# RWKV keys and output: low ranks and key preparation in one stage, inverse roots taken on packed sums and spread by TensorE

## The chip, the cores and the metric

The kernel runs on one core of one Trainium2 chip. The metric is the device time of one execution in microseconds (us), and a kernel's figure is the median over its runs. PE is TensorE (PEld its weight loads), DVE is VectorE, ACT is ScalarE, POOL is GpSimd and SP is SyncE, which here issues DMAs.

## The reference, cut to what matters

The program is a chain of layers over 256 context and 256 latent tokens of width 1024, in fp32. The change concerns the second layer's mixer, an RWKV-7 block with 16 heads of 64. `h` is the layer's input after its norm, and `shifted` holds each token's neighbour.

```python
def rwkv_project(h, shifted, mu, w_rkv, w0, w1, w2, a0, a1, a2, g1, g2, kvec):
    xx = shifted - h
    xr, xw, xk, xv, xa, xg = (h + xx * mu[i] for i in range(6))
    ...
    lw = jnp.einsum("zblr,zrd->zbld", jnp.tanh(jnp.einsum("bld,zdr->zblr", xw, w1)), w2) + w0[:, None, None, :]
    decay = jnp.exp(-jnp.exp(-jax.nn.softplus(-lw.astype(jnp.float32)) - 0.5))
    a = jax.nn.sigmoid(a0 + (xa @ a1) @ a2)
    g = jax.nn.sigmoid(xg @ g1) @ g2
    kk = to_heads(k * kvec[0], RW_HEADS).astype(jnp.float32)
    kk = kk / jnp.maximum(jnp.sqrt(jnp.sum(kk * kk, axis=-1, keepdims=True)), 1e-12)
    k = k * (1 + (a - 1) * kvec[1])
...
def rwkv_out(y, p, kvec, lnx, w_o):
    y = head_layernorm(from_heads(y), lnx[0], lnx[1], RW_HEADS, r.dtype)
    bonus = jnp.sum((r * k * kvec[2]).reshape(bn, L, RW_HEADS, RW_HEAD), axis=-1, keepdims=True) * v.reshape(bn, L, RW_HEADS, RW_HEAD)
    return ((y + bonus.reshape(bn, L, D)) * g) @ w_o
```

Two places divide by a root: each key vector of 64 by its length, and each head's centred output by its standard deviation. Both are one number per head and token.

## The kernel before, in words

Activations lie transposed: partition and chunk `n` (`DC` = 8 chunks of `P` = 128) give the channel, columns are the tokens, `TT` = 512 of them or, for the latent half alone, `LAT` = 256. A chunk holds two heads, 64 partitions each. `core.bank(i)` is PSUM bank i, 128 x 512 fp32. An fp32 matmul shows as two records in the trace.

The program is a sequence of stages. Each is a `core.engines_block()` with one instruction stream written by hand for each engine; streams meet through counters (`x.count(ins)` raises one, `wait_ge(x.sem, x.at(n))` waits for it), and a barrier ends the stage. So nothing of a stage starts before the one ahead has ended on every engine. Within a stage the order of an engine's work is the order of the code. `Chain.ended` (L221) makes DVE wait for its own instruction to have written its result before it goes on.

`rwkv_project` (L1875) makes r, k and v, and then calls `rwkv_low_rank_stage` (L1821) three times: for a (rank 64), for the two decays (2 x 64) and for the gate's hidden values (rank 128, latent tokens only). In each, SP loads the weights, DVE mixes the eight chunks into `rw.kk` (L1871), PE projects them down (L1850), ACT applies the function (L1863), PE projects up chunk by chunk into four banks in turn (L1858) and ACT takes each with a sigmoid and a bias (L1885, L1889).

The key block (L1894 to L1935) follows as a fourth program. Per chunk: DVE scales k into `rw.kk` (L1921), ACT squares (L1905), PE multiplies with `head_ones`, a block matrix of ones that both sums over each head and spreads the sum over its 64 partitions (L1915), ACT takes the root of the full 128 x 512 (L1909); DVE does the two running sums of the decays (L1926, L1927), the blend of k (L1928, L1929), the maximum, the reciprocal and two products (L1932 to L1935). The scan stage (`rwkv_scan_stage`) comes next, and then `rwkv_out_stage` (L2276): gate matmuls, means, squares, sums, a root per chunk (L2325), and for each chunk six chained DVE instructions, the reciprocal first (L2340 to L2346). The matmul with `w_o` follows.

Of the kernel before, what the change touches and what calls it, by code (L numbers as in the profile page):

```python
# [25 lines left out]
P = 128  # L26
D = 1024
# [1793 lines left out]
def rwkv_low_rank_stage(core, st, rw, mu, w1_parts, rank, func, w2, parts, store, tokens, keep=None):  # L1821

    nc = core.nc
    T = tokens.stop - tokens.start
    with ExitStack() as ctx, core.engines_block() as block:
        w1s = core.sb("w1s", [P, DC, rank], ctx=ctx)
        w2s = None if keep else core.sb("w2s", [rank, D], ctx=ctx)
        hidden = keep or core.sb("hidden", [rank, T], ctx=ctx)
        loaded, mixed, hid, hid_done, out, taken = (core.counter("low_" + n) for n in ("loaded", "mixed", "hidden", "hidden_done", "out", "taken"))

        @block.sync
        def _(sp):
            each = rank // len(w1_parts)
            for i, w in enumerate(w1_parts):
                loaded.count(sp.dma_start(w1s[:, :, i * each:(i + 1) * each], w.rearrange("(k p) r -> p k r", p=P)), 16)
            if not keep:
                loaded.count(sp.dma_start(w2s[:], w2), 16)

        @block.vector
        def _(dve):  # L1840
            for k in range(DC):
                ins = rwkv_mix(core, st, rw, mu, tokens, k)
            mixed.count(ins)

        @block.tensor
        def _(pe):
            pe.wait_ge(mixed.sem, mixed.at(1))
            pe.wait_ge(loaded.sem, loaded.at(loaded.n))
            for k in range(DC):
                ins = nc.tensor.matmul(core.bank(0)[0:rank, 0:T], w1s[:, k], rw.kk[:, k, tokens], start=k == 0, stop=k == DC - 1)  # L1850
            hid.count(ins)
            pe.wait_ge(hid_done.sem, hid_done.at(1))
            for i, rows in enumerate(parts):
                for n in range(DC):
                    m = i * DC + n
                    if m >= 4:
                        pe.wait_ge(taken.sem, taken.at(m - 3))
                    out.count(nc.tensor.matmul(core.bank(4 + m % 4)[:, 0:T], w2s[rows, n * P:(n + 1) * P], hidden[rows], start=True, stop=True))  # L1858

        @block.scalar  # L1860
        def _(act):
            act.wait_ge(hid.sem, hid.at(1))
            hid_done.count(nc.scalar.activation(hidden[:], core.bank(0)[0:rank, 0:T], func))  # L1863
            for m in range(len(parts) * DC):
                act.wait_ge(out.sem, out.at(m + 1))
                taken.count(store(m // DC, m % DC, core.bank(4 + m % 4)[:, 0:T]))


# [6 lines left out]
def rwkv_project(core, st, rw, scope):  # L1875
# [4 lines left out]
    for i, (mu, dst, tokens) in enumerate(((0, rw.r, lat), (2, rw.k, all_), (3, rw.v, all_))):  # L1880
# [3 lines left out]
    rwkv_low_rank_stage(core, st, rw, 4, [A["rw_a1"][0]], 64, ACT.Copy, A["rw_a2"][0], [slice(0, 64)],  # L1884
                        lambda i, n, bank: nc.scalar.activation(rw.b[:, n], bank, ACT.Sigmoid, bias=st.V("rw_a0", n)), all_)  # L1885

    rwkv_low_rank_stage(core, st, rw, 1, [A["rw_w1"][0, 0], A["rw_w1"][0, 1]], 128, ACT.Tanh, A["rw_w2"][0].rearrange("z r d -> (z r) d"),
# [3 lines left out]


    with ExitStack() as ctx, core.engines_block() as block:
        square = core.sb("square", [P, 2, TT], ctx=ctx)  # L1894
        norm = core.sb("norm", [P, 2, TT], ctx=ctx)
        blend = core.sb("blend", [P, TT], ctx=ctx)
        rest = core.sb("rest", [P, DC], ctx=ctx)
# [1490 lines left out]
```

## Time and profile before

| | |
|---|---|
| median of 3 runs | 4298.67 us (4285.52 to 4303.33) |
| the profiled execution | 4288.41 us, its span 4286.7 us |
| mean granted PE clock | 0.882 |
| PE, DVE, ACT, POOL busy | 3474.8, 2634.5, 1446.4, 1134.8 us |
| three low-rank calls and key block | 1262.79 to 1400.00 us |
| scan stage, PE at work | about 1410 to 1741 us |
| output stage | about 1742 to 1795 us |

Times in the trace count from the span's start. A row of the timeline gives start, duration, engine, line, operation, the names it writes and reads, how many, and in brackets the idle time before it and what ended that. A row of stretches gives, for each span of time, its length and then the busy time of PE, PEld, DVE, ACT and POOL with the number of instructions, the granted clock as a share of 2.4 GHz, the DMA engines' busy share and the rate. A row of the costliest groups ends with busy time, mean ns of one, and idle time before them.

### The profile page before, as it was taken

What the parts mean: (1) busy time and instruction counts of PE and PEld (TensorE: products, weight loads), DVE (VectorE), ACT (ScalarE), POOL (GpSimd) and SP (SyncE); (2) the same over time, 40 slices, a digit from 0 to 9 for tenths busy, and PEclk for the clock granted to TensorE, in tenths of its full rate; (3) what the DMA queues carried; (4) which work ended last, traced back from release to release, by engine and by line L of the source; (5) the groups of instructions that cost most, each with busy time, mean ns of one, the idle gap of its engine ahead of it and who ended that gap; (6) DMA issues with size and microseconds to landing.
All of it is one profiled execution on the core that took longest, in us unless ns stands there. A gap on an engine that the chain in (4) does not pass through costs nothing. (4 is left out here: it accounts for less than half of the span.)

```text
span 4286.7 us, 72099 instructions
## 1 busy us (share of the span) xinstructions
PE 3474.8 (81%) x26108; PEld 2716.2 (63%) x26108; DVE 2634.5 (61%) x4257; ACT 1446.4 (34%) x2637; POOL 1134.8 (26%) x1074
## 2 busy tenths in 40 slices
PE   5887769999583788579765898777779999999997
PEld 2744447854451777567664686665557877778876
DVE  2437658887736445656637341145448988888887
ACT  1123320000212665210012100013237777777775
POOL 0000004421000211000200120000037777777775
PEclk7998879999796899789877898866779999999999
DMA  7310013355210000244930583420139999999995
GB/s 286 98 42 1 1 40 108 96 175 179 77 47 15 4 4 5 97 130 141 314 94 1 197 293 108 98 83 1 40 146 336 334 322 320 327 331 336 317 322 214
DMA packets 335218, 651.43 MB, mean 152 GB/s; under 512 B 68414, under 2 KB 193450, under 8 KB 334826
## 3 DMA queue, kind: packets, MB, share of 16 engines
q1 hardware_dynamic: 311193, 561.84, 38.5%
q0 software_dynamic: 23040, 83.90, 5.7%
q8 instruction: 160, 2.62, 0.3%
q10 hardware_dynamic: 720, 2.23, 0.1%
q14 instruction: 105, 0.85, 0.1%
HBM read 646.85 MB, written 1.05 MB: 151 GB/s over the span
## 5 line engine op out<-in xcount | busy, mean ns | idle before, releaser
L3188 DVE TENSOR_TENSOR weights_lo<-raw_ring,weights_hi 128x704 fp32r<-128x704 f32 (+1 forms) x376 | 423.8, 1165 | 116.0 <-ACT weights_hi L3149 115.0
L3070 POOL TENSOR_TENSOR weights_lo<-raw_ring,weights_hi 128x192 fp32r<-128x192 f32 (+1 forms) x376 | 393.4, 1059 | 135.8 <-ACT weights_hi L3149 98.2
L3149 ACT ACTIVATE weights_hi<-raw_ring 128x896 fp32r<-128x896 f32 (+1 forms) x376 | 364.7, 987 | 180.1 <-PE bank_pair L3125 174.4
L3125 PE MATMUL bank_pair<-weights_hi,expert_x_hi 128*128 128x512 f32 (+1 forms) x1024 | 315.5, 390 | 57.0 <-POOL weights_lo L3070 49.5
L323 PE MATMUL bank_pair<-H,ring_up 128*128 128x256 f32 x1408 | 310.1, 382 | 23.2 <-DMA ring_up<-in_ffn_w_up 10.3
L323 PEld LDWEIGHTS bank_pair<-H,ring_up 128*128 128x128 f32 x1408 | 268.7, 192 | 64.2 <-DMA ring_up<-in_ffn_w_up 10.5
L3188 DVE TENSOR_TENSOR weights_lo<-H,weights_hi 128x704 fp32r<-128x704 f32 (+1 forms) x240 | 282.7, 1214 | 27.0 <-ACT weights_hi L3149 26.7
L3125 PE MATMUL bank_pair<-weights_lo,expert_x_hi 128*128 128x512 f32 (+1 forms) x1024 | 298.6, 373 | 0.0
L3125 PE MATMUL bank_pair<-weights_hi,expert_x_lo 128*128 128x512 f32 (+1 forms) x1024 | 298.4, 372 | 0.0
L323 PE MATMUL bank_pair<-x_hi,ring_hi_in 128*128 128x512 f32 (+1 forms) x576 | 210.1, 365 | 94.7 <-DVE ring_lo_in L298 81.9
L3070 POOL TENSOR_TENSOR weights_lo<-H,weights_hi 128x192 fp32r<-128x192 f32 (+1 forms) x240 | 261.0, 1098 | 66.7 <-ACT weights_hi L3149 55.6
L3149 ACT ACTIVATE weights_hi<-H 128x896 fp32r<-128x896 f32 (+1 forms) x240 | 236.4, 994 | 72.2 <-PE bank_pair L3125 71.8
L323 PE MATMUL bank_pair<-ffn_h,ring_down 128*128 128x512 f32 (+1 forms) x704 | 235.2, 496 | 19.3 <-DMA ring_down<-in_ffn_w_down 15.1
L3125 PEld LDWEIGHTS bank_pair<-weights_hi,expert_x_hi 128*128 128x128 f32 x1024 | 181.5, 193 | 106.3 <-issue 65.1
L895 POOL TENSOR_TENSOR norm_work<-X 128x512 f32<-128x512 f32 x7 | 8.2, 1172 | 880.9 <-SPq L196 880.9
L323 PEld LDWEIGHTS bank_pair<-ffn_h,ring_down 128*128 128x128 f32 x704 | 136.1, 195 | 118.0 <-issue 89.0
L3125 PEld LDWEIGHTS bank_pair<-weights_hi,expert_x_lo 128*128 128x128 f32 x1024 | 191.0, 192 | 24.8
L323 PE MATMUL bank_pair<-x_lo,ring_hi_in 128*128 128x512 f32 (+1 forms) x576 | 206.4, 358 | 0.0
L323 PE MATMUL bank_pair<-x_hi,ring_lo_in 128*128 128x512 f32 (+1 forms) x576 | 206.0, 358 | 0.0
L3125 PEld LDWEIGHTS bank_pair<-weights_lo,expert_x_hi 128*128 128x128 f32 x1024 | 189.5, 191 | 25.1
L323 PEld LDWEIGHTS bank_pair<-x_hi,ring_hi_in 128*128 128x128 f32 x576 | 114.1, 198 | 117.5 <-DVE ring_lo_in L298 85.0
L573 DVE SCALAR_TENSOR_TENSOR mod_sums_ada<-mod_ring_ada,act,mod_sums_ada 128x512 f32 (+1 forms) x192 | 144.3, 752 | 41.9 <-DMA mod_ring_ada<-in_w_ada 35.5
(619 smaller groups left out, 7400.3 us busy)
## 6 DMA issues: line engine op xcount, KB each, us to landing
raw_ring<-in_moe_w_gate SPq DMA_DIRECT2D x72, 896.0 KB, 5.8
raw_ring<-in_moe_w_up SPq DMA_DIRECT2D x64, 896.0 KB, 5.1
ring_up<-in_ffn_w_up SPq DMA_DIRECT2D x110, 512.0 KB, 3.5
mod_ring_ada<-in_w_ada POOLq DMA_DIRECT2D x96, 512.0 KB, 6.8
raw_ring<-in_moe_w_down SPq DMA_DIRECT2D x48, 1024.0 KB, 7.1
H<-in_moe_w_gate SPq DMA_DIRECT2D x40, 896.0 KB, 6.1
H<-in_moe_w_up SPq DMA_DIRECT2D x40, 896.0 KB, 6.0
H<-in_moe_w_down SPq DMA_DIRECT2D x32, 1024.0 KB, 7.3
```

The source lines that it names most:

```text
L323: ins = self.core.nc.tensor.matmul(self.banks[o][:, 0:moving.shape[1]], lhs, moving, start=(s == self.first[o] and k == 0 and i == 0), sto ...
L573: self.core.nc.vector.scalar_tensor_tensor(at, self.ring[:, s, k % self.PART], self.st.act[:, k, c:c + 1], at, ALU.mult, ALU.add).then_inc ...
L895: nc.gpsimd.tensor_tensor(work[0][:, q], jobs[0].x(q), jobs[0].x(q), ALU.mult).then_inc(pool_squared.sem, 1)
L3070: nc.gpsimd.tensor_tensor(lo[:, u % CUTS, at].bitcast(F32R), raw_part(u)[:, at], hi[:, u % CUTS, at], ALU.subtract).then_inc(pool_parted.s ...
L3125: ins = nc.tensor.matmul(banks[half][:, 0:b - a], x, w[:, a:b], start=start and i == 0, stop=stop and i == 2)
L3149: nc.scalar.activation(hi[:, u % CUTS, 0:n].bitcast(F32R), raw_part(u), ACT.Copy).then_inc(cut.sem, 1)
L3188: nc.vector.tensor_tensor(lo[:, u % CUTS, 0:n].bitcast(F32R), raw_part(u)[:, 0:n], hi[:, u % CUTS, 0:n], ALU.subtract).then_inc(dve_parted ...
```

## The change

The four programs become one stage, `rwkv_keys_stage`. All weights are loaded at its start. DVE mixes into `rw.b` and the two decay tensors, whose final values come later, so that `rw.kk` is free for the squares. ACT squares `rw.k` directly. PE sums with 32 columns of `head_ones` (48 to 79: 16 of one head and 16 of the other), so that four chunks' sums fill one bank, 32 partitions each. The root, the maximum and the reciprocal are then taken on two banks' worth instead of eight, and PE spreads each chunk's two rows over 128 partitions with `pick`, a matrix that DVE fills from the identity. The eight turns then handle a chunk each. The output stage is changed in the same way, with sums of 256 tokens, all eight chunks in one bank.

```diff
-    rwkv_low_rank_stage(core, st, rw, 4, [A["rw_a1"][0]], 64, ACT.Copy, A["rw_a2"][0], [slice(0, 64)],
...
-    with ExitStack() as ctx, core.engines_block() as block:
-        square = core.sb("square", [P, 2, TT], ctx=ctx)
...
+    rwkv_keys_stage(core, st, rw)
...
+def rwkv_keys_stage(core, st, rw):
...
+        pick = a1[:].rearrange("p k r -> p (k r)").rearrange("p (j m) -> p j m", j=4)
+        blend = w1[:].rearrange("p k r -> p (k r)").rearrange("p (two t) -> p two t", two=2)
+        square = rw.kk
+        mixed_a, mixed_w, mixed_g = rw.b, rw.decay[0], rw.decay[1][:, :, lat]
...
+        HID_A, HID_W, TOTAL = core.bank(0), core.bank(1), [core.bank(2), core.bank(3)]
+        FACTOR, OUT_W, OUT_A = core.bank(4), [core.bank(5), core.bank(6)], core.bank(7)
...
+        @block.tensor
+        def _(pe):
+            for i in (0, 1):
+                pe.wait_ge(squared.sem, squared.at(4 * i + 4))
+                for j in range(4):
+                    ins = nc.tensor.matmul(TOTAL[i][32 * j:32 * j + 32], st.C("head_ones")[:, 48:80], square[:, 4 * i + j], start=True, stop=True)
+                ins.then_inc(summed.sem, 1)
...
+            for n in range(DC):
+                cols = slice(n * P, (n + 1) * P)
+                if n == 0:
+                    pe.wait_ge(pick_ready.sem, pick_ready.at(1))
+                if n:
+                    pe.wait_ge(unit.sem, unit.at(n))
+                nc.tensor.matmul(FACTOR, pick[:, n % 4], root[:, n // 4], start=True, stop=True).then_inc(spread.sem, 1)
+                if n == 0:
+                    pe.wait_ge(kept_w.sem, kept_w.at(1))
+                    pe.wait_ge(kept_a.sem, kept_a.at(1))
+                    pe.wait_ge(loaded["g1"].sem, loaded["g1"].at(16))
+                    pe.wait_ge(mixed.sem, mixed.at(3))
+                    for k in range(DC):
+                        ins = nc.tensor.matmul(HID_A[:, 0:LAT], g1[:, k], mixed_g[:, k], start=k == 0, stop=k == DC - 1)
+                    ins.then_inc(hid_g.sem, 1)
+                else:
+                    pe.wait_ge(decayed.sem, decayed.at(n))
+                for z in (0, 1):
+                    rows = slice(64 * z, 64 * z + 64)
+                    ins = nc.tensor.matmul(OUT_W[z], w2[rows, cols], hidden_w[rows], start=True, stop=True)
+                ins.then_inc(out_w.sem, 1)
+                if n:
+                    pe.wait_ge(rated.sem, rated.at(n))
+                nc.tensor.matmul(OUT_A, a2[:, cols], hidden_a[:], start=True, stop=True).then_inc(out_a.sem, 1)
...
+            for n in range(DC):
+                act.wait_ge(out_w.sem, out_w.at(n + 1))
+                for z in (0, 1):
+                    ins = nc.scalar.activation(rw.decay[z][:, n], OUT_W[z], ACT.Sigmoid, bias=st.V("rw_w0", z * DC + n))
+                ins.then_inc(decayed.sem, 1)
+                act.wait_ge(out_a.sem, out_a.at(n + 1))
+                nc.scalar.activation(rw.b[:, n], OUT_A, ACT.Sigmoid, bias=st.V("rw_a0", n)).then_inc(rated.sem, 1)
+                act.wait_ge(rated.sem, rated.at(n + 1))
+                act.wait_ge(bounded.sem, bounded.at(1))
                 if n >= 2:
...
+                    act.wait_ge(updated.sem, updated.at(n - 1))
+                nc.scalar.activation(blend[:, n % 2], rw.b[:, n], ACT.Identity, scale=st.V("rw_kvec", DC + n), bias=rest[:, n:n + 1]).then_inc(blended.sem, 1)
...
+            mix(mixed_a, 4, all_)
+            mix(mixed_w, 1, all_)
+            nc.vector.tensor_scalar(rest[:], st.V("rw_kvec", DC, DC), -1.0, 1.0, ALU.mult, ALU.add)
+            dve.wait_ge(rooted.sem, rooted.at(2))
+            nc.vector.tensor_scalar(root[:], root[:], 1e-12, None, ALU.max).then_inc(bounded.sem, 1)
+            dve.wait_ge(bounded.sem, bounded.at(1))
+            for i in (0, 1):
+                nc.vector.reciprocal(root[:, i], root[:, i]).then_inc(inverted.sem, 1)
+            dve.wait_ge(hid_a.sem, hid_a.at(1))
...
+            mix(mixed_g, 5, lat)
             for n in range(DC):
...
+                dve.wait_ge(spread.sem, spread.at(n + 1))
+                nc.vector.scalar_tensor_tensor(rw.kk[:, n], rw.k[:, n], st.V("rw_kvec", n), FACTOR, ALU.mult, ALU.mult).then_inc(unit.sem, 1)
+                dve.wait_ge(decayed.sem, decayed.at(n + 1))
                 nc.vector.tensor_tensor_scan(rw.decay[0][:, n], st.C("keep_fwd"), rw.decay[0][:, n], 0.0, ALU.mult, ALU.add)
                 nc.vector.tensor_tensor_scan(rw.decay[1][:, n, ::-1], st.C("keep_bwd")[:, ::-1], rw.decay[1][:, n, ::-1], 0.0, ALU.mult, ALU.add)
...
+                dve.wait_ge(blended.sem, blended.at(n + 1))
+                dve.wait_ge(unit.sem, unit.at(n + 1))
+                nc.vector.tensor_tensor(rw.k[:, n], rw.k[:, n], blend[:, n % 2], ALU.mult)
+                nc.vector.scalar_tensor_tensor(rw.b[:, n], rw.b[:, n], -1.0, rw.kk[:, n], ALU.mult, ALU.mult).then_inc(updated.sem, 1)
...
 def rwkv_out_stage(core, st, rw):
...
+            for n in range(DC):
+                ins = nc.tensor.matmul(half(0, n), st.C("head_ones"), rw.y[:, n], start=True, stop=True)
...
+            for n in range(DC):
+                if n % 2 == 0:
+                    dve.wait_ge(bonus.sem, bonus.at(n // 2 + 1))
+                nc.vector.tensor_tensor(own[:, n % 2], half(0, n), rw.v[:, n, lat], ALU.mult).then_inc(owned.sem, 1)
+                dve.wait_ge(owned.sem, owned.at(n + 1))
+                dve.wait_ge(scaled.sem, scaled.at(n + 1))
+                nc.vector.scalar_tensor_tensor(cen[:, n], cen[:, n], st.V("rw_lnx", DC + n), own[:, n % 2], ALU.add, ALU.add).then_inc(joined.sem, 1)
```

How the order changes, at the places the prediction speaks of (names ending in `_17` are the compiler's short forms of `a1`, `w1`, `w2`, `a2`, `g1` and the decay tensors). On PE, low ranks and key block before:

```order
L1850 MATMUL bank_pair<-rw_kk,w1s 64x512 x8
L1858 MATMUL bank_pair<-hidden,w2s 128x512 x8
L1850 MATMUL bank_pair<-rw_kk,w1s 128x512 x8
L1858 MATMUL bank_pair<-hidden,w2s 128x512 x16
L1850 MATMUL bank_pair<-rw_kk,w1s 128x256 x8
L1915 MATMUL bank_pair<-square,const 128x512 x8
```

And now, up to the second turn:

```order
L1886 MATMUL bank_pair<-rw_kk,const 32x512 x8
L1891 MATMUL bank_pair<-rw_b,a_17 64x512 x8
L1896 MATMUL bank_pair<-rw_decay_17,w_17 128x512 x8
L1906 MATMUL bank_pair<-root,a_17 128x512
L1913 MATMUL bank_pair<-rw_decay_17,g_17 128x256 x8
L1919 MATMUL bank_pair<-hidden_w,w_17 128x512 x2
L1923 MATMUL bank_pair<-hidden_a,a_17 128x512
L1906 MATMUL bank_pair<-root,a_17 128x512
L1919 MATMUL bank_pair<-hidden_w,w_17 128x512 x2
```

The sums stand first, the upward projections are dealt out over the turns, and the gate's projection stands between the first spread and the first decay matmuls. On DVE, the key block before, from `rest` to the first turn's end:

```order
L1920 TENSOR_SCALAR rest<-vec 128x8
L1921 TENSOR_SCALAR rw_kk<-rw_k,vec 128x512 x2
L1926 SCALAR_TENSOR_TENSOR rw_decay_17<-const,rw_decay_17 128x512
L1927 SCALAR_TENSOR_TENSOR rw_decay_17<-const,rw_decay_17 128x512
L1928 TENSOR_SCALAR blend<-rw_b,vec,rest 128x512
L1929 TENSOR_TENSOR rw_k<-rw_k,blend 128x512
L1932 TENSOR_SCALAR norm<-norm 128x512
L1933 RECIPROCAL norm<-norm 128x512
L1934 SCALAR_TENSOR_TENSOR rw_kk<-rw_kk,norm 128x512
L1935 SCALAR_TENSOR_TENSOR rw_b<-rw_b,rw_kk 128x512
```

And now the whole of DVE's stage, to the first turn's end:

```order
L1955 SCALAR_TENSOR_TENSOR rw_b<-Y,vec,H 128x512 x8
L1955 SCALAR_TENSOR_TENSOR rw_decay_17<-Y,vec,H 128x512 x8
L1960 TENSOR_SCALAR rest<-vec 128x8
L1962 TENSOR_SCALAR root<-root 128x1024
L1965 RECIPROCAL root<-root 128x512 x2
L1969 TENSOR_SCALAR a_17<-const 128x128 x4
L1955 SCALAR_TENSOR_TENSOR rw_decay_17<-Y,vec,H 128x256 x8
L1974 SCALAR_TENSOR_TENSOR rw_kk<-rw_k,vec,bank_pair 128x512
L1976 SCALAR_TENSOR_TENSOR rw_decay_17<-const,rw_decay_17 128x512
L1977 SCALAR_TENSOR_TENSOR rw_decay_17<-const,rw_decay_17 128x512
L1980 TENSOR_TENSOR rw_k<-rw_k,w_17 128x512
L1981 SCALAR_TENSOR_TENSOR rw_b<-rw_b,rw_kk 128x512
```

A turn has five instructions in place of nine, and all reciprocals stand ahead of the turns. On DVE in the output stage, now, to the first turn's end:

```order
L2407 SCALAR_TENSOR_TENSOR cen<-bank_pair,Y 128x256 x8
L2409 SCALAR_TENSOR_TENSOR rk<-X,vec,rw_k 128x256 x8
L2412 COPY pick<-const 128x128 x4
L2415 TENSOR_SCALAR root<-bank_pair 128x512
L2417 RECIPROCAL root<-root 128x512
L2421 SCALAR_TENSOR_TENSOR cen<-cen,vec,bank_pair 128x256 x8
L2425 TENSOR_TENSOR own<-bank_pair,rw_v 128x256
L2428 SCALAR_TENSOR_TENSOR cen<-cen,vec,own 128x256
L2430 TENSOR_TENSOR H<-cen,Y 128x256
```

`rk` and `cen` have changed places, and a turn has three instructions where six stood (L2340 to L2346).

## Rows read from the trace of the kernel before

**Rows 1.** Stretches: us, busy time by engine (count), clock, DMA share, GB/s

```profile
1262.79:1286.00 23.21, 15.95 (x32) 5.43 (x32) 5.39 (x8) 7.38 (x11) 0.00 (x0) 0.85 0.10 23
...
1325.60:1400.00 74.40, 15.34 (x16) 3.60 (x16) 72.39 (x73) 11.00 (x17) 0.00 (x0) 0.53 0.00 0
1430.00:1470.00 40.00, 37.49 (x1434) 33.77 (x1428) 17.62 (x51) 28.52 (x92) 10.49 (x15) 1.00 0.02 5
1741.00:1795.00 54.00, 15.97 (x64) 13.46 (x64) 40.66 (x75) 9.91 (x25) 0.00 (x0) 0.68 0.03 10
```

**Rows 2.** Timeline of DVE, first and last work of the four calls

```profile
1263.11 5.39 DVE L1871 SCALAR_TENSOR_TENSOR rw_kk<-Y,vec,H 128x512 f32<-128x512 f32 x8 [23.24 <-PEq L196]
...
1399.26 0.69 DVE L1935 SCALAR_TENSOR_TENSOR rw_b<-rw_b,rw_kk 128x512 f32<-128x512 f32 x1
```

**Rows 3.** Timeline of DVE, one chunk's turn in the key block

```profile
1335.75 0.49 DVE L1921 TENSOR_SCALAR rw_kk<-rw_k,vec 128x512 f32<-128x512 f32 x1
1336.15 1.22 DVE L1926 TENSOR_TENSOR_SCAN rw_decay<-const,rw_decay 128x512 f32<-128x512 f32 x1
1337.29 1.20 DVE L1927 TENSOR_TENSOR_SCAN rw_decay<-const,rw_decay 128x512 f32<-128x512 f32 x1
1338.40 0.52 DVE L1928 TENSOR_SCALAR blend<-rw_b,vec,rest 128x512 f32<-128x512 f32 x1
1338.96 0.69 DVE L1929 TENSOR_TENSOR rw_k<-rw_k,blend 128x512 f32<-128x512 f32 x1
1339.68 0.43 DVE L1932 TENSOR_SCALAR norm<-norm 128x512 f32<-128x512 f32 x1
1340.14 3.35 DVE L1933 RECIPROCAL norm<-norm 128x512 f32<-128x512 f32 x1
1343.53 0.69 DVE L1934 SCALAR_TENSOR_TENSOR rw_kk<-rw_kk,norm 128x512 f32<-128x512 f32 x1
1344.26 0.69 DVE L1935 SCALAR_TENSOR_TENSOR rw_b<-rw_b,rw_kk 128x512 f32<-128x512 f32 x1
```

**Rows 4.** Timeline of DVE, the output stage

```profile
1742.51 3.26 DVE L2331 SCALAR_TENSOR_TENSOR rk<-X,vec,rw_k 128x256 f32<-128x256 f32 x8 [0.34 <-PEq L196]
...
1762.76 1.74 DVE L2340 RECIPROCAL std<-std 128x256 f32<-128x256 f32 x1
...
1765.45 0.42 DVE L2344 TENSOR_TENSOR rk<-bank_pair,rw_v 128x256 f32<-128x256 f32 x1
...
1794.02 0.43 DVE L2346 TENSOR_TENSOR H<-cen,Y 128x256 f32<-128x256 f32 x1
```

**Rows 5.** Costliest groups of ACT, 1262.9 to 1400.1

```profile
L1905 ACT ACTIVATE square<-rw_kk 128x512 f32<-128x512 f32 x8 | 5.0, 631 | 34.6 <-DVE rw_kk L1921 34.6
```

**Rows 6.** Timeline of PE, tiled matmuls of the first modulation stage

```profile
49.13 3.64 PE L670 MATMUL bank_pair<-first_mod_ring,wide_act 128*32 128x512 f32 x32
52.70 1.95 PE L656 MATMUL bank_pair<-mod_pick,mod_rows 128*128 128x2 f32 x16
```

**Rows 7.** Timeline of PE, matmuls of the low-rank calls

```profile
1268.55 8.82 PE L1850 MATMUL bank_pair<-rw_kk,w1s 128*64 128x512 f32 x16 [7.85 <-DVE rw_kk L1871]
...
1301.74 12.46 PE L1858 MATMUL bank_pair<-hidden,w2s 64*128 64x512 f32 x32 [0.69 <-ACT hidden L1863]
```

**Rows 8.** Timeline of ACT, first low-rank call

```profile
1278.01 1.28 ACT L1885 ACT_TABLE_LOAD   x1
1279.31 1.45 ACT L1885 ACTIVATE rw_b<-bank_pair,vec 128x512 f32<-128x512 f32 x2
```

**Rows 9.** Timeline of PE, the output stage's last matmuls

```profile
1758.44 3.62 PE L2313 MATMUL bank_pair<-square,const 128*128 128x256 f32 x16
```

**Rows 10.** Stretches within the output stage, same columns

```profile
1758.50:1762.00 3.50, 3.50 (x17) 2.79 (x15) 2.27 (x6) 1.81 (x5) 0.00 (x0) 1.00 0.00 0
1766.00:1768.00 2.00, 0.00 (x0) 0.00 (x0) 1.97 (x3) 0.00 (x0) 0.00 (x0) 0.75 0.00 0
```

**Rows 11.** Costliest groups of DVE, the whole span

```profile
L2938 DVE TENSOR_SCALAR sits<-const,at,cos 128x128 f32<-128x128 f32 x16 | 4.2, 346 | 0.0
```

More of the change, by code:

```diff
@@ L1903, in _ @@
             for n in range(DC):
-                act.wait_ge(scaled.sem, scaled.at(n + 1))
-                squared.count(nc.scalar.activation(square[:, n % 2], rw.kk[:, n], ACT.Square))
-                act.wait_ge(summed.sem, summed.at(n + 1))
-                if n >= 2:
-                    act.wait_ge(scaled.sem, scaled.at(n + 1))
-                rooted.count(nc.scalar.activation(norm[:, n % 2], core.bank(n), ACT.Sqrt))
-        @block.tensor
-        def _(pe):
-            for n in range(DC):
-                pe.wait_ge(squared.sem, squared.at(n + 1))
-                summed.count(nc.tensor.matmul(core.bank(n), st.C("head_ones"), square[:, n % 2], start=True, stop=True))
+                nc.scalar.activation(square[:, n], rw.k[:, n], ACT.Square, scale=st.V("rw_kvec", n)).then_inc(squared.sem, 1)
@@ L1917, in _, with mix @@
         @block.vector
         def _(dve):
-            c = Chain(dve, chain)
-            c.ended(nc.vector.tensor_scalar(rest[:], st.V("rw_kvec", DC, DC), -1.0, 1.0, ALU.mult, ALU.add))
-            scale = lambda n: scaled.count(nc.vector.tensor_scalar(rw.kk[:, n], rw.k[:, n], st.V("rw_kvec", n), None, ALU.mult))
-            scale(0)
+            def mix(to, mu, tokens):
+                for k in range(DC):
+                    ins = nc.vector.scalar_tensor_tensor(to[:, k], st.Y[:, k, tokens], st.V("rw_mu", mu * DC + k), st.H[:, k, tokens], ALU.mult, ALU.add)
+                ins.then_inc(mixed.sem, 1)
@@ L2327, in _ @@
+            act.wait_ge(var.sem, var.at(1))
+            nc.scalar.activation(root[:], root[:], ACT.Sqrt).then_inc(rooted.sem, 1)
+            for n in range(0, DC, 2):
+                act.wait_ge(gate_ready.sem, gate_ready.at(n // 2 + 1))
+                nc.scalar.activation(gate[:, n:n + 2], core.bank(n // 2).rearrange("p (n t) -> p n t", n=2), ACT.Copy).then_inc(gate_copied.sem, 1)
         @block.vector
         def _(dve):
-            c = Chain(dve, chain)
             for n in range(DC):
-                rk_s.count(nc.vector.scalar_tensor_tensor(rk[:, n], rw.r[:, n], st.V("rw_kvec", 2 * DC + n), rw.k[:, n, lat], ALU.mult, ALU.mult))
+                if n % 2 == 0:
+                    dve.wait_ge(meaned.sem, meaned.at(n // 2 + 1))
+                nc.vector.scalar_tensor_tensor(cen[:, n], half(0, n), -1.0 / RW_HEAD, rw.y[:, n], ALU.mult, ALU.add).then_inc(centred.sem, 1)
```

199 lines of the change are left out of this document (105 added, 94 removed).

## The prediction

> **What bounds the kernel now.** The program is a row of stages that meet at a barrier, so I read the two stages that change and leave the rest. The stretches come first [rows 1]. From 1262.79 to 1400.00, 137 us, four small programs run one after another. In the first low-rank call DVE is busy 5.39 of 23.21 us and PE 15.95: mixing, projection and eviction take turns. In the key block DVE is busy 72.39 of 74.40 us and nobody else above 16. So the first part is bound by hand-overs between engines, the second by DVE alone. The DVE timeline gives the ends [rows 2]: first work at 1263.11, last end at 1399.26 + 0.69 = 1399.95, which is 136.8 us. One chunk's turn [rows 3] is nine instructions that begin at 1335.75 and end at 1344.95, 9.2 us, of which the reciprocal is 3.35; ACT's square and root lie under it.
>
> The output stage [rows 4] runs from 1742.51 to 1794.02 + 0.43 = 1794.45, 51.9 us. Its second half is eight turns on DVE from 1762.76, (1794.45 - 1762.76) / 8 = 3.96 us each, of which the reciprocal is 1.74.
>
> **The change, the key stage.** I write times from the stage's first DVE work, 0 = 1263.11.
>
> DVE. It mixes for a and for w at once, 2 x 5.39 [rows 2], with `rest` to 11.0. Then one maximum over both halves of `root`: 2 x 0.43 [rows 3] as a bound from above, to 11.8; two reciprocals, 2 x 3.35, to 18.5. Eight reciprocals have become two: 6 x 3.35 = 20.1 us of DVE work is gone, with 8 x 0.49 of scaling, 8 x 0.52 of blending (now ACT's) and 7 maxima. Four instructions that fill `pick` are new; no row has them. The bounds are nothing and 4 x 0.35 for another 128x128 operation [rows 11]; I take 1.0, near the upper one, since the column count is the same: 19.5. The gate's mix is eight of 256 columns, 3.26 as for `rk` [rows 4]: 22.8.
>
> Is the root there at 11.0? ACT squares straight from `rw.k` with the scale inside, 8 x 0.63 [rows 5], 5.0 at most. The sums write 32 columns of the array each. The nearest row is PE's tiled work in the first modulation stage: 32 records, two to a matmul and so 16 matmuls, in 3.64 us [rows 6], 0.91 for four, which run side by side. A full matmul of 256 columns takes 3.62 / 8 = 0.45 [rows 9] at a granted clock of 1.00 [rows 10], 2.4 GHz, so one of 512 takes 0.9; I use 0.87, as less start-up is in it. Both groups of sums are then done near 7 even at 1.2 GHz, the roots at 7.7. DVE waits for nothing there. If the four do not overlap, at the lower clock first, PE is 4 to 5 us later and 3 of that reach the end.
>
> PE. After the sums comes a's projection, 8 x 0.87, to 13.7; then w's to 20.7; then the first spread to 21.6. That `mixed` and `loaded` are waited for costs nothing: w's mix ended at 11.0, and the weights, which in the calls of before landed about when the mix ended, are now all asked for at the start. The gate's projection waits for DVE's mix at 22.8 and takes 3.62 [rows 9], to 26.4. Only then comes the first pair of decay matmuls, 2 x 0.87 to 28.1, and two sigmoids, 1.45 [rows 8], to 29.6. **Here is the new wait**: behind `decayed(1)` stand DVE's scans, and DVE has had only 0.7 us of work since 22.8, so it idles some 6 us. Turn 0 ends with scans and two products, 1.14 + 1.11 + 0.69 + 0.69: 33.2. ACT's two table loads, 1.28 each [rows 8] and as many as before, lie under PE's projections; uncovered they would add 2.6.
>
> The seven turns that follow. DVE's five instructions take 0.67 + 1.14 + 1.11 + 0.67 + 0.67 = 4.26 us: the starts of the scans [rows 3], and 5.39 / 8 for the others [rows 2], since none waits for its predecessor. Against it runs a ring: DVE's key product frees the factor bank, PE spreads the next chunk and makes two decay matmuls, ACT makes two sigmoids, DVE scans. From the product's end that is 3 x 0.87 + 0.3 for start-up and hand-over + 1.45 + 0.1 = 4.46. The two decay matmuls sit on different row halves of the array; 16 such took 12.46 us [rows 7], 0.78 each, so some overlap exists. Bounds for a turn are 4.26 and 4.46; I take 4.4: 7 x 4.4 = 30.8. The stage ends at 64.0. **Gain 136.8 - 64.0 = 72.8 us**, bounds 75 (pairs side by side) and 69 (sums in a row).
>
> **The change, the output stage**, 0 = 1742.51. The mean no longer waits for the gate: PE takes 3.6, DVE centres behind it until 4.6, then `rk` 3.26 to 7.9, `pick` 1.0 to 8.9, one shift of 512 columns to 9.4. Squares, sums and the gate matmuls (3.6) lie under that. One root on ACT, 0.6, one reciprocal 3.35: 13.5. Spreads on PE 3.6 with DVE's scaling behind them: 18.1. The last loop has three dependent instructions instead of six: 0.46 + 0.46 + 0.34 = 1.3 us, its first pair of bonus matmuls ready at 18.2, 8 x 1.28 = 10.2: 28.4. **Gain 51.9 - 28.4 = 23.5 us.** PE idles from about 9.5 to 13.5; in the old stage it ended at 1758.44 + 3.62 = 1762.06 and the granted clock was 0.75 over 1766 to 1768, so it fell about 5 us after. Four should not do it; if it does, 2 us are lost. Bounds 26 to 32.
>
> **The sum.** 72.8 + 23.5 = 96.3. The profiled execution took 4288.4, so 4192.1 against its own time. The three runs lie at 4285.5 to 4303.3 with the median at 4298.7; the mean of all four is 4294.0, and I predict from that: **4198 us**. With the bounds (90 to 99) and the spread of the runs the likeliest case alone is 4185 to 4212.
>
> **The rivals.**
>
> *The turns run at 1.2 GHz*, 12 in 100. PE now works in pieces between waits, and the same pieces at the lower clock make the ring 3 x 1.74 + 0.3 + 1.45 + 0.1 = 7.1 a turn: 7 x 2.7 = 19 more, 4217. For it: in the key block of before the clock was 0.53 [rows 1], with PE idle 7 us in 9. Against it: in the new turn PE has 3.5 us of work in 4.4 and no gap above 1; the scan, PE busy 37.49 of 40 with short gaps, ran at 1.00 [rows 1]. The Trainium skill, "TensorE: Matmul & The Clock Gate", section "A second HAM failure mode: psum-queue depth-cycling", says that short idles between groups of matmuls as they cycle through PSUM banks can make the clock swing. By that page the time would be this rival's.
>
> *Each change of tiling stalls PE*, 7 in 100. A turn goes from a whole-array matmul to half-array ones and back. If each change cost one matmul's time, 0.87, the ring would be 5.3 and the seven turns 6 us longer: 4204. The rows speak against it: tiled matmuls of 3.64 us from 49.13 are followed by whole-array ones at 52.70, before the last record's end at 52.77 [rows 6]. The Trainium skill, "TensorEngine Tiling (Array Packing)", section "Key Properties", states that changing the tiling mode drains the engine; the trace shows no such stall.
>
> *The merged stage does not overlap*, 3 in 100. If a wait holds DVE for the whole ring each turn, ring and DVE's own work add up, 4.5 + 4.3 = 8.8: 7 x 4.4 = 31 more, 4229. The order of instructions speaks against it: the spread waits only for the product of the chunk before.
>
> *Slower than before*, 2 in 100. Only the scan between the two stages is large enough: 331 us from 1410 to 1741, PE busy 94% at 1.00 [rows 1]. If the new, shorter stage before it left PE at 1.2 GHz in it, up to 300 us would be added; past 96 us, about a third of the scan at the lower clock, the change loses. Against it: the key block already handed over at 0.53 and the scan reached 1.00 by itself.
>
> **How the numbers follow.** Likeliest 76 in 100; the rivals have 12, 7, 3 and 2. The range reaches from 4180 to 4228: the bounds, the runs' spread, and the clock rival with some spread. What a measurement can tell from no change is about 0.5%, 21 us. Every case but the last keeps over 60 us, so faster 0.96, same 0.02 (a part of the scan at the lower clock), slower 0.02.
>
> **What would show it.** In the profile after: key stage near 64 us and output stage near 28 from first to last DVE work; reciprocals two of 512 columns and one of 512; DVE idle some 6 us before the first scan; turns of 4.3 to 4.5 us at a clock near 1.00; four sums within 1 to 2 us. I am wrong if the turns exceed 5 us, if the clock in them is nearer 0.5, if DVE waits for `rooted`, or if stages outside these two change by more than a few us.

## The result, and the profile after

The changed kernel takes 4148.22 us, the median of four runs from 4140.98 to 4161.19; the kernel before has 4292.10 (median of four, 4282.08 to 4303.33). The ratio is 0.9676, 95% interval 0.9642 to 0.9711. That is 144 us less where 96 were forecast, and below the range. The profiled execution took 4148.6 us, with a span of 4146.7.

The two stages first, stretches of the changed kernel in the columns of [rows 1], from the first VectorE work to the last (the output stage from the end of the scan's last VectorE instruction):

```profile
1253.96:1315.06 61.10, 46.51 (x128) 16.57 (x128) 54.50 (x72) 31.44 (x47) 0.00 (x0) 0.94 0.15 35
1657.57:1689.39 31.82, 19.10 (x80) 14.54 (x80) 24.21 (x55) 6.97 (x14) 0.00 (x0) 0.84 0.05 17
```

The same two stretches of the kernel before:

```profile
1263.11:1399.89 136.78, 58.54 (x112) 22.53 (x112) 86.36 (x97) 29.82 (x45) 0.00 (x0) 0.67 0.06 16
1742.20:1794.45 52.25, 15.97 (x64) 13.46 (x64) 39.52 (x72) 9.91 (x25) 0.00 (x0) 0.67 0.03 11
```

The key stage went from 136.8 to 61.1 us (64.0 forecast), the output stage from 52.3 to 31.8 (28.4 forecast, 28.7 from the same start). Together 96.1 us, and the forecast was 96.3. The scan between them is as long as before, 342 us, at a granted clock of 0.97 for 0.96. So the sum of the two stages is right, and the missing 48 us lie elsewhere. Laying the two traces side by side instruction by instruction, the changed kernel is 9 us ahead before the changed stages begin (1253.96 for 1263.11), 105 us ahead after the output stage, 98 where GpSimd begins the first expert (3077.7 for 3175.4 in the rows below), and 140 at the end (4146.7 for 4286.7). The first 9 are a difference between two executions: e1 below, with the same code as the kernel before up to there, begins the stage at 1253.61. What adds the last 42 us is the expert stage, whose code the change does not touch.

This is that stage in the kernel before, by the line where GpSimd makes the low part of an expert's tokens, the first work of its loop over the eight experts:

```profile
L3065 POOL TENSOR_TENSOR expert_x_lo<-seated,expert_x_hi x8: 2339/2340/2342, 3175.4 to 4120.4; 128x1024 fp32r<-128x1024 f32 x8
its engine sat idle before it (us, times) until:
  ACT expert_x_hi L3144: 75.2, 1
  issue: 37.8, 7
```

and the same line in the changed kernel:

```profile
L3156 POOL TENSOR_TENSOR expert_x_lo<-seated,expert_x_hi x8: 2338/3141/3147, 3077.7 to 3982.8; 128x1024 fp32r<-128x1024 f32 x8
its engine sat idle before it (us, times) until:
  ACT expert_x_hi L3235: 75.2, 1
```

From the first expert to the eighth are 945.0 us before and 905.1 after: 135.0 and 129.3 an expert, 40 us in all. Before, GpSimd idled 37.8 us in seven pieces of 5.4 us ahead of this instruction, "issue", for nothing that the profile shows. After, no such piece is left. One of them on GpSimd's timeline of the kernel before:

```profile
3440.20 1.40 POOL L3070 TENSOR_TENSOR weights_lo<-const,weights_hi 128x224 fp32r<-128x224 f32 x1
3447.18 2.34 POOL L3065 TENSOR_TENSOR expert_x_lo<-seated,expert_x_hi 128x1024 fp32r<-128x1024 f32 x1 [5.59 <-issue]
```

The loop's end lies between the two rows. TensorE waits for GpSimd here, and ScalarE (7.00 us) and VectorE (6.94 us) wait behind TensorE:

```profile
3450.20 1.11 PE L3125 MATMUL bank_pair<-weights_hi,expert_x_hi 128*128 128x512 f32 x2 [5.83 <-POOL weights_lo L3070]
```

The second thing that differs is the page's instruction queue, packets and MB, before:

```profile
q14 instruction: 105, 0.85, 0.1%
```

and after:

```profile
q14 instruction: 66, 0.54, 0.0%
```

The packets are of some 8 KB. In the expert stage there are 56 before and 19 after, so 37 more over the seven returns of the loop, five or so to a round: two of them while GpSimd idles at the return, two or so in the next 10 us, and the others later in the body.

Why would another output stage change that? GpSimd waits on two counters at each unit of work, `cut` and `used`, against a register value made of a base, the expert's number and the unit. A value that it worked out for one counter is used again where the other needs the same one. How often that happens depends on the distance of the two bases, and these are left over from whatever stages used the same semaphores earlier:

```
                       base of cut   base of used   units that reuse a value   GpSimd's loop body
kernel before              397           384                  13               269 instructions
changed kernel             465           411                  54               228 instructions
```

Distances of 397 - 384 = 13 and 465 - 411 = 54 are the numbers of units that reuse a value, and 54 - 13 = 41 is the difference of the bodies. The changed kernel also has three stages fewer ahead of this loop, four programs having become one, which makes nine fewer instructions on GpSimd before it. Length and place of the loop body both moved, by accident.

### The profile page after: what moved, and what is told of

Its sections match the earlier page's. It is cut to its first block and busy times, and to the rows that moved or that the text cites. A ratio compares the mean times of both kernels' runs of the same rounds, so it can differ in the third digit from the quotient of the medians.

```text
span 4146.7 us, 71734 instructions
## 1 busy us (share of the span) xinstructions
PE 3445.2 (83%) x26140; PEld 2695.3 (65%) x26140; DVE 2622.0 (63%) x4214; ACT 1443.2 (35%) x2628; POOL 1145.1 (28%) x1074
## 5 line engine op out<-in xcount | busy, mean ns | idle before, releaser
L3279 DVE TENSOR_TENSOR weights_lo<-raw_ring,weights_hi 128x704 fp32r<-128x704 f32 (+1 forms) x376 | 451.4, 1242 | 58.5 <-ACT weights_hi L3240 57.7
L3161 POOL TENSOR_TENSOR weights_lo<-raw_ring,weights_hi 128x192 fp32r<-128x192 f32 (+1 forms) x376 | 403.8, 1088 | 120.9 <-ACT weights_hi L3240 95.5
L3279 DVE TENSOR_TENSOR weights_lo<-H,weights_hi 128x704 fp32r<-128x704 f32 (+1 forms) x240 | 292.5, 1261 | 16.4 <-ACT weights_hi L3240 16.4
L559 POOL DMA_DIRECT2D mod_ring_ada<-in_w_ada x96 | 69.4, 723 | 376.3 <-DVE mod_sums_ada L573 188.3
```

The source lines that it names most:

```text
L559: eng.dma_start(self.ring[:, s], self.w[:, k:k + self.PART, ds(g * self.WIDE, self.WIDE)]).then_inc(self.landed[s].sem, 16)
L3161: nc.gpsimd.tensor_tensor(lo[:, u % CUTS, at].bitcast(F32R), raw_part(u)[:, at], hi[:, u % CUTS, at], ALU.subtract).then_inc(pool_parted.s ...
L3279: nc.vector.tensor_tensor(lo[:, u % CUTS, 0:n].bitcast(F32R), raw_part(u)[:, 0:n], hi[:, u % CUTS, 0:n], ALU.subtract).then_inc(dve_parted ...
```

## The experiments

Where the runs share a chip, their kernel before took 4283.48, 4282.94 and 4278.85 us in the three groups.

**The loop body alone.** First the length, each way round. e1, in the kernel before:

```diff
+        cut.base += 41
...
+            act.sem_inc(cut.sem, 41)
```

> The kernel before, with one counter's start raised by 41, so that GpSimd's loop body over the experts' units is 41 register instructions shorter (228 rows for 269) and nothing else differs. Theory 1 (the length of GpSimd's loop body decides whether it stalls at each expert's start): the 7 stalls of about 5.6 us at the first weight cast of an expert go, the time falls by about 40 us to about 4252 us, ratio about 0.991. Theory 2 (the MoE stage gained by the time of its entry or by what the RWKV stages leave behind): the time stays at about 4292 us and the 7 stalls stay.

Measured: 4235.83 us, ratio 0.9899 (0.9874 to 0.9925), 48 us less. GpSimd's seven idle pieces are gone and the queue carries 68 packets:

```profile
L3066 POOL TENSOR_TENSOR expert_x_lo<-seated,expert_x_hi x8: 2339/3142/3151, 3160.4 to 4066.0; 128x1024 fp32r<-128x1024 f32 x8
its engine sat idle before it (us, times) until:
  ACT expert_x_hi L3147: 73.7, 1
```

An addition to a counter's base, with no work changed, gives a third of the whole gain. The stalls and the time went together as theory 1 had it, and theory 2 is out. Then e2, in the changed kernel:

```diff
+        used.base += 41
...
+            pe.sem_inc(used.sem, 41)
```

> The changed kernel, with the other counter's start raised by 41, so that GpSimd's loop body is as long as it was before (269 rows). Theory 1: the 7 stalls of about 5.6 us come back, the time rises by about 40 us to about 4188 us, ratio to the kernel before about 0.976. Theory 2: the time stays at about 4148 us, ratio 0.967, with no stall at an expert's start.

Measured: 4151.43 us, ratio 0.9689 (0.9667 to 0.9711), and no idle piece. With a body as long as before nothing stalls: a miss for theory 1, which had length alone. The body lies nine instructions earlier here than in the kernel before. So the next pair moved it. e5 is e2 with nine more instructions on GpSimd:

```diff
-            pool.sem_inc(pool_parted.sem, UNITS)
+            pool.sem_inc(pool_parted.sem, UNITS - 9)
+            for _ in range(9):
+                pool.sem_inc(pool_parted.sem, 1)
             with pool.Fori(0, EXPERTS) as e:
...
```

> The changed kernel with GpSimd's long loop body (269 instructions per expert) and nine more one-step increments on GpSimd ahead of the loop, so that the loop also starts at the same instruction of GpSimd's program as in the kernel before (the changed kernel has nine fewer ahead of it, since one stage is gone). Theory 3 (length and place together decide: instructions come in blocks of 8 KB, and a body that touches one block more than can be held is fetched anew at each return): the 7 stalls come back, five packets of 8 KB per expert on the instruction queue, and the time rises by about 40 us to about 4191 us, ratio about 0.978. Theory 4 (the stalls belong to something else that the whole kernel before has, not to GpSimd's program): no stall, about 4151 us, ratio 0.969.

Measured: 4186.00 us, ratio 0.9768 (0.9746 to 0.9789); the stall is back:

```profile
L3159 POOL TENSOR_TENSOR expert_x_lo<-seated,expert_x_hi x8: 2337/2338/2340, 3079.9 to 4026.9; 128x1024 fp32r<-128x1024 f32 x8
its engine sat idle before it (us, times) until:
  ACT expert_x_hi L3239: 75.1, 1
  issue: 37.2, 7
```

Nine increments of a semaphore, ahead of a loop and outside it, cost 35 us. Theory 4 is out: the rest of this kernel is the changed one. e6 is the kernel before with 32 such instructions, the body itself as it was:

> The kernel before with the same long loop body (269 instructions), which 32 one-step increments on GpSimd push 32 instructions further on. Theory 3: the body touches one block less, the 7 stalls are gone, the time falls by about 43 us to about 4241 us, ratio about 0.990. Theory 4, or length alone: the stalls stay and the time is that of the kernel before, ratio 1.000.

Measured: 4240.96 us, ratio 0.9894 (0.9871 to 0.9916), none of the seven idle pieces, 69 packets. The last of this series leaves the place alone and makes the body 13 instructions longer than the one of e2 (`used.base += 60` for 41):

> The changed kernel, nothing moved, with GpSimd's loop body at 282 instructions (the other counter's start raised by 60, so that no register value is used twice). Theory 3: the body starts nine instructions before that of the kernel before and ends four behind it, so it reaches the same block: the 7 stalls are back, about 4190 us, ratio 0.978. Rival (only a start at exactly the old place stalls, as with the nine increments): no stall, 4151 us, ratio 0.969.

Measured: 4186.85 us, ratio 0.9785 (0.9767 to 0.9803), and on the line of its first work, idle time by what ended it:

```profile
  ACT expert_x_hi L3237: 75.3, 1
  issue: 32.5, 7
```

The changed kernel on the same chip (e10 below) takes 4146.79 us, so the stalls cost 40 us here. The rival of e11, that only the old start stalls, is out.

The seven cases, with s for the place at which the body starts in the kernel before:

```
kernel                     body from   to        stalls
before                     s           s + 269   7
e5, after, 269, moved      s           s + 269   7
e11, after, 282            s - 9       s + 273   7
e2, after, 269             s - 9       s + 260   none
changed kernel, 228        s - 9       s + 219   none
e1, before, 228            s           s + 228   none
e6, before, 269, moved     s + 32      s + 301   none
```

In these cases a body stalls if it begins at s or earlier and ends at s + 269 or later. It does not if it ends by s + 260, nor if it begins at s + 32. Two boundaries fit that: one between s + 260 and s + 269, one between s and s + 32, and a body that crosses both stalls at each return, with packets on the instruction queue. The Trainium skill, "Runtime: NRT & Kernel Launch", section "Instruction fetch mechanics", says that most engines, TensorE apart, hold two blocks of 256 instructions, read in sequence, and that a taken branch to a block that isn't held waits for a fetch. By that page the boundaries are 256 apart, at about s + 5 to s + 13 and s + 261 to s + 269, and only bodies that touch three blocks stall. All seven cases agree. They do not show the size of a block: blocks of 128 instructions, one to a packet of 8 KB, of which three can be held, would give the same seven answers. The page adds that a boundary costs little since the fetch is hidden; the jump back here does not hide it, and costs 5.4 us each time (4.6 in e11).

**One stage at a time**, both with the short body. e3 has the new low-rank and key stage and the old output stage, e4 the reverse. The function of the other stage is the old one, and the distance of the two counters is set to the changed kernel's:

```diff
+        lead = used.base - cut.base + 54
+        cut.base += max(lead, 0)
+        used.base += max(-lead, 0)
...
```

> The new low-rank and key stage with the old output stage, and the short loop body (228 rows). Theory 1: 40 us of the MoE stage and 76 us of the key stage: about 4176 us, ratio about 0.973. Theory 2 (the MoE gain hangs on both stages being new): about 4216 us at most gained from the key stage alone.

> The old low-rank and key stages with the new output stage, and the short loop body (228 rows). Theory 1: 40 us of the MoE stage and 20 us of the output stage: about 4232 us, ratio about 0.986; together with the run of the new key stage alone the two gains add up to the whole. Theory 2: about 4272 us, the output stage's 20 us alone.

Measured: e3 4165.43 us, ratio 0.9733 (0.9710 to 0.9756); e4 4226.30 us, ratio 0.9866 (0.9843 to 0.9888). Neither has a stall, and both ratios are those of theory 1. Against e1, on the same chip and with no stall, the new key stage gives 70 us of its local 76, the new output stage only 10, where its trace is 20 us ahead at the end of that stage. The two sum to 80, and e2, which has both, is 84 below e1. So by these medians some 10 us of the output stage's gain do not reach the end. The stretch from the output stage's end to the experts' first weights, the same work in both, of e1 and then of e4:

```profile
1814.70:3209.30 1394.60, 1059.41 (x5419) 877.41 (x5418) 634.09 (x1414) 231.65 (x628) 120.75 (x143) 0.83 0.40 128
```

```profile
1793.60:3204.80 1411.20, 1074.88 (x5420) 887.59 (x5419) 634.83 (x1416) 232.00 (x628) 120.74 (x143) 0.81 0.39 126
```

It is 16.6 us longer in e4: TensorE is busy 15.5 us more with as many matmuls, VectorE and ScalarE are busy for the same time, and the granted clock is 0.81 for 0.83. In e3 the same stretch takes 1398.3 us at 0.83. So in these two executions the time is lost to TensorE's lower clock in later stages. That the shorter output stage brings it about is not shown. From the output stage's end to GpSimd's first expert, again the same work in all, the four kernels with the old output stage take 1376 (e1), 1381 (before), 1385 (e3) and 1391 us (e6), and the nine with the new one 1383 (e9) to 1397 (e2). One execution each, the two groups overlap, and e1 is the shortest of all. The 10 us are also no more than the half width of the intervals.

**TensorE's part in the two stages.** e7 takes the gate's projection from in front of the first decays and gives each turn one of its eight matmuls:

```diff
-        mixed_a, mixed_w, mixed_g = rw.b, rw.decay[0], rw.decay[1][:, :, lat]
+        mixed_a, mixed_w, mixed_g = rw.b, rw.decay[0], st.Y[:, :, 0:CTX]
...
-                    for k in range(DC):
-                        ins = nc.tensor.matmul(HID_A[:, 0:LAT], g1[:, k], mixed_g[:, k], start=k == 0, stop=k == DC - 1)
-                    ins.then_inc(hid_g.sem, 1)
...
                 nc.tensor.matmul(OUT_A, a2[:, cols], hidden_a[:], start=True, stop=True).then_inc(out_a.sem, 1)
...
+                ins = nc.tensor.matmul(HID_A[:, 0:LAT], g1[:, n], mixed_g[:, n], start=n == 0, stop=n == DC - 1)
+                if n == DC - 1:
+                    ins.then_inc(hid_g.sem, 1)
...
```

> The changed kernel with the gate's projection taken out of the way of the first decays: its mixed input lies in the context half of Y, and each of the 8 turns multiplies one chunk of it behind its own low-rank products. Theory A (the 5.2 us for which VectorE waits ahead of the first scan are the gate's 3.7 us of matmuls, which stand in front of the first decays on TensorE): the wait falls to about 1.5 us, the turns keep their 4.09 us, and the key stage takes about 57.4 us for 61.1. Rival (TensorE is as full in a turn as VectorE): each turn grows by the added 0.5 us and the stage stays at 61.

Measured: the key stage takes 57.6 us, from 1250.14 to 1307.70, one execution 4138.58 us. VectorE's timeline at the first turns of e7:

```profile
1273.16 0.75 DVE L1975 SCALAR_TENSOR_TENSOR rw_kk<-rw_k,vec,bank_pair 128x512 f32<-128x512 f32 x1 [1.41 <-PE bank_pair L1906]
1275.53 1.23 DVE L1977 TENSOR_TENSOR_SCAN rw_decay<-const,rw_decay 128x512 f32<-128x512 f32 x1 [1.62 <-ACT rw_decay L1940]
...
1279.63 1.22 DVE L1977 TENSOR_TENSOR_SCAN rw_decay<-const,rw_decay 128x512 f32<-128x512 f32 x1
...
1283.72 1.22 DVE L1977 TENSOR_TENSOR_SCAN rw_decay<-const,rw_decay 128x512 f32<-128x512 f32 x1
```

The wait ahead of the first scan is 1.62 us, 1.5 expected, and turns still take 4.09 us. Theory A holds to 0.2 us: the gate's matmuls stood in the way, and TensorE has room for them in the turns.

e8 fills the gap ahead of the spreads in the output stage with the first four bonus products:

```diff
+            pe.wait_ge(rk_ready.sem, rk_ready.at(DC))
+            bonuses(range(4))
             pe.wait_ge(inverted.sem, inverted.at(1))
             pe.wait_ge(picked.sem, picked.at(1))
...
+            bonuses(range(4, DC))
...
```

> The changed kernel with the first 4 of 8 bonus products (1.8 us of TensorE work at full clock) put ahead of the spreading of the root, where TensorE is idle for 3.6 us. Theory A (the spread ran at the lower clock because TensorE had stood idle before it): the granted clock stays at 1.00, the spreads take 3.6 us for 5.4, and the output stage about 30 us for 31.8. Rival (the low clock comes from what the stage does as a whole and not from that gap): the spreads still take about 5.4 us, and the stage 31 to 32 us.

Measured: the output stage takes 30.05 us, one execution 4147.98 us. TensorE's timeline there:

```profile
1671.09 3.72 PE L2374 MATMUL bank_pair<-rw_gate_hidden,rw_kk 128*128 128x256 f32 x16
1675.76 1.97 PE L2381 MATMUL bank_pair<-rk,const 128*128 128x256 f32 x8 [0.94 <-ACT Y L2403]
1678.43 3.72 PE L2389 MATMUL bank_pair<-root,pick 128*128 128x256 f32 x16 [0.71 <-DVE root L2420]
```

and the granted clock over the spreads:

```profile
1678.00:1682.00 4.00, 3.57 (x17) 3.16 (x18) 2.78 (x7) 0.00 (x0) 0.00 (x0) 1.00 0.00 0
```

The spreads take 3.72 us at 1.00, for 5.41 us in the changed kernel. The gap of 3.6 us before them had cost 1.7, as theory A had it. The means at the stage's start, which the edit leaves alone, take 5.38 us as in the changed kernel.

**Both edits together**, beside the changed kernel as it is.

> The changed kernel with both edits that the last two runs tried: the gate's projection spread over the turns, and the first 4 bonus products ahead of the spreads. Theory A (each edit removes time that nothing else covers): 3.5 us in the key stage and 1.7 us in the output stage, 5 us less than the changed kernel on the same chip. Rival (TensorE's clock is granted lower in the stages behind, as in the kernels whose output stage is short): the two stages are shorter by 5 us, and the whole by less than 3 us.

> The changed kernel as it is, on the same chip as the one with both edits and as the kernel before: ratio 0.968 by both theories, 4145 to 4150 us where the kernel before takes 4283.

Measured: with both 4137.09 us, ratio 0.9662 (0.9649 to 0.9676); as it is 4146.79 us, ratio 0.9683 (0.9668 to 0.9697). The medians are 9.7 us apart, 5 expected, and the intervals overlap. In the profile the two stages take 57.5 and 30.05 us, 5.3 less than in the changed kernel, so theory A holds for the two stages. The whole fell by more than that and not by less, but with the intervals overlapping the rival, under 3 us for the whole, is not excluded. It is the fastest of all kernels here by its median.

## Why the prediction was wrong, point by point

**The step that failed** is the first sentence: "I read the two stages that change and leave the rest". The sum assumed that everything else keeps its time, and the prediction named that as a way to be wrong: "if stages outside these two change by more than a few us". The expert stage changed by 40 us. What the runs showed in its place: GpSimd's stalls at the returns of its loop, 37.8 us in the kernel before, are gone, since the change altered the length and the place of that loop. Two signs could be seen beforehand: the seven idle pieces of 5.4 us on GpSimd's line of the kernel before, and the loop body there that shrinks from 269 instructions to 228. They would not have given the sum, since the length alone does not decide (e2).

How much of the miss is this step? e5 is the changed kernel with the stall still in it. Its ratio of 0.9768 on 4292.1 us is 4192.5 us; 4198 was forecast, and the range of 4180 to 4228 holds it. The four pairs that differ in the stall alone put it at 48 (e1), 42 (e6), 35 (e5 for e2) and 40 us (e11 for e10). The miss was 48. The 13 us at most that the stall leaves of it are no more than the interval of the ratio, 15 us to either side.

**The key stage**, forecast 64.0 us, measured 61.1. VectorE's timeline of the changed kernel, from the reciprocals to the first scan:

```profile
1265.36 6.56 DVE L1965 RECIPROCAL root<-root 128x512 f32<-128x512 f32 x2
1271.84 0.56 DVE L1969 TENSOR_SCALAR a<-const 128x128 f32<-128x128 f32 x4
1272.31 3.25 DVE L1955 SCALAR_TENSOR_TENSOR rw_decay<-Y,vec,H 128x256 f32<-128x256 f32 x8
1276.97 0.75 DVE L1974 SCALAR_TENSOR_TENSOR rw_kk<-rw_k,vec,bank_pair 128x512 f32<-128x512 f32 x1 [1.40 <-PE bank_pair L1906]
1282.88 1.23 DVE L1976 TENSOR_TENSOR_SCAN rw_decay<-const,rw_decay 128x512 f32<-128x512 f32 x1 [5.17 <-ACT rw_decay L1941]
```

From 0 = 1253.96, forecast and then measured: the maximum's end 11.8, 11.4; the reciprocals' 18.5, 18.0; `pick` 19.5, 18.4 (0.56 us for four, where 1.0 was taken); the gate's mix 22.8, 21.6. VectorE waited for no root, as forecast. The new wait is there, 1.40 + 5.17 us for "some 6". It ends at 28.9, forecast 29.6. TensorE's timeline of the same stretch:

```profile
1256.55 1.93 PE L1886 MATMUL bank_pair<-rw_kk,const 128*32 128x512 f32 x8 [5.00 <-ACT rw_kk L1928]
1259.00 1.93 PE L1886 MATMUL bank_pair<-rw_kk,const 128*32 128x512 f32 x8 [0.52 <-ACT rw_kk L1928]
1260.86 8.14 PE L1891 MATMUL bank_pair<-rw_b,a 128*64 128x512 f32 x16
1268.94 7.13 PE L1896 MATMUL bank_pair<-rw_decay,w 128*128 128x512 f32 x16
1275.91 1.02 PE L1906 MATMUL bank_pair<-root,a 128*128 128x512 f32 x2
1276.77 3.71 PE L1913 MATMUL bank_pair<-rw_decay,g 128*128 128x256 f32 x16
1280.41 1.13 PE L1919 MATMUL bank_pair<-hidden_w,w 64*128 64x512 f32 x4
```

Four sums take 1.93 us at a granted clock of 0.50, so they ran side by side, as the bound from [rows 6] had it at the lower clock. The projections took 8.14 and 7.13 us for 7.0 each and ended at 22.1 for 20.7. With the spread behind them TensorE was free for the gate's projection at 22.8, and VectorE's mix had ended at 21.6. The forecast had it the other way round, TensorE free at 21.6 and the mix at 22.8. So the projection began at the forecast 22.8, for the wrong reason: two errors of 1.2 us that cancel, which is luck.

Seven turns of 4.4 us were taken, between bounds of 4.26 and 4.46; they took 4.09, below both. VectorE had no idle time in them: its scans follow each other at 1.13 and 1.12 us, and the three others at 0.58, 0.60 and 0.66, where a start-to-start of 0.67 had been taken for all. So the turn is VectorE's own, not the ring's. One turn of the ring, behind a key product that ends at 1299.35 (1298.60 + 0.75):

```profile
1299.40 1.13 PE L1906 MATMUL bank_pair<-root,a 128*128 128x512 f32 x2 [1.06 <-DVE rw_kk L1974]
1300.45 1.13 PE L1919 MATMUL bank_pair<-hidden_w,w 64*128 64x512 f32 x4
1301.63 1.26 ACT L1941 ACTIVATE rw_decay<-bank_pair,vec 128x512 f32<-128x512 f32 x2 [1.40 <-PE bank_pair L1919]
```

From the product's end to the sigmoids' at 1302.89 are 3.5 us, where 4.46 was taken. The two decay matmuls, four records on two row halves, take 1.13 us together, as the two records of the whole-array matmul before them do: they lie side by side, where 0.87 each had been taken. Even the 4.46 was no bound for a turn: the next key product waits for its spread and not for the scans, so with the prediction's own figures the ring would set (4.26 + 4.46) / 2 = 4.36 us. The clock over all the turns:

```profile
1282.88:1315.06 32.18, 20.70 (x56) 6.51 (x54) 32.18 (x39) 19.95 (x30) 0.00 (x0) 0.99 0.00 1
```

It was 0.99, so the rival with turns at 1.2 GHz did not come, although TensorE was busy for only 64% of the stretch; the psum cycling that the Trainium skill warns of ("TensorE: Matmul & The Clock Gate", section "A second HAM failure mode: psum-queue depth-cycling") did not lower it here. Nor did a stall at each change of tiling, though every turn changes between whole and half arrays: the whole-array matmul above ends at 1300.53, and the ones on half arrays begin at 1300.45. Nor the rival of a stage that does not overlap, whose turn was 8.8 us.

**The output stage**, forecast 28.4 us, measured 31.8. The clock is the term that was mis-sized. "Four should not do it": it did. TensorE's timeline of the stage:

```profile
1657.90 5.38 PE L2362 MATMUL bank_pair<-Y,const 128*128 128x256 f32 x16 [2.71 <-PEq L196]
1663.21 0.64 PE L2368 MATMUL bank_pair<-square,const 128*32 128x256 f32 x8
1664.57 0.64 PE L2368 MATMUL bank_pair<-square,const 128*32 128x256 f32 x8 [0.73 <-ACT square L2395]
1665.14 3.72 PE L2374 MATMUL bank_pair<-rw_gate_hidden,rw_kk 128*128 128x256 f32 x16
1672.48 5.41 PE L2380 MATMUL bank_pair<-root,pick 128*128 128x256 f32 x16 [3.62 <-DVE root L2417]
1677.72 3.62 PE L2387 MATMUL bank_pair<-rk,const 128*128 128x256 f32 x16
```

and the granted clock over the first and the fifth of these:

```profile
1658.00:1663.00 5.00, 5.00 (x16) 4.00 (x16) 2.18 (x6) 1.70 (x5) 0.00 (x0) 0.66 0.32 108
...
1672.00:1677.00 5.00, 4.52 (x13) 3.67 (x14) 2.12 (x5) 0.00 (x0) 0.00 (x0) 0.66 0.00 0
```

The means take 5.38 us and the spreads 5.41, where both were taken at 3.6: 1.8 us each, and both times VectorE waits. The estimate for the fall, "about 5 us after" the last matmul, was read off one stretch of [rows 10]; here the clock was 0.66 after 3.6 us without a matmul, and 0.66 after 2.7 before the means. For the spreads e8 shows it by itself: with no gap above 0.94 us ahead of them they ran at 1.00. No run changes the gap before the means. The rest fits: the reciprocal 3.35, the last loop 1.31 us a turn for 1.28.

**The sum** of both stages was 96.3 and is 96.1, two misses of 3 us that cancel: luck again. At the end of the program both together are worth 84 us where neither kernel stalls (e2 against e1) and 97 where both do (e5 against the kernel before), so these runs do not show that any of it is lost behind them.

**Slower than before**, the last rival, did not come: the scan took its 342 us at 0.97. The prediction's "PE busy 94% at 1.00" was one stretch of 40 us; over the whole scan of the kernel before TensorE is busy for 295 of 342 us, at 0.96.

## What to carry to other kernels

A loop's return can cost more than anything in its body: an engine that idles for some us at every round with "issue" as the only reason, beside packets on the instruction queue at the same moments, may be fetching its own loop again. Then count the instructions of the body and shift it: fewer register operations, or a few instructions more ahead of it, may take the stall away, and an unrelated edit may bring or remove it. So before a change of one stage is judged, compare the length and place of every engine's loops in the others, and look at the profile stage by stage, or a gain of 96 us is read as one of 144.

Sums over heads that share one bank, one root and one reciprocal for all, and a spread by TensorE are worth it where a reciprocal per chunk had filled VectorE; what remains to be done then is to keep TensorE's first long product out of the way of the first turn, and its gaps short.

## What was not expected of the hardware

- GpSimd's return to the start of a loop body of 269 instructions cost 5.4 us, 37.8 us over seven returns, and to that of a body of 282 4.6 us (e11). It cost nothing for the body of 269 begun 9 instructions earlier or 32 later.
- Four products of 32 output rows each run side by side at either clock: 1.93 us for four of 512 columns at a granted clock of 0.50, 0.64 for four of 256 at 1.00. Two products of 512 columns on the two row halves of the array take the time of one on the whole array, 1.13 us.
- After a gap of 3.6 us without matmuls the next ones ran partly at the lower level of the granted clock, 5.41 us for 3.62; with gaps of at most 0.94 us it stayed at 1.00.
